# The three taps of a short convolution: from products with diagonal matrices on TensorE to f32 operations on ScalarE and VectorE

## What was changed

The diagonal matrices and sc_tail's products on TensorE are gone. PJ is kept in f32, not bf16. ScalarE makes the last tap from PJ into a new f32 buffer SCV (sc_tap), in its program directly ahead of the copies of the next block. VectorE adds the other two taps to SCV with one scalar_tensor_tensor each over 1024 positions, and multiplies by BJ once over 1024 positions. The semaphore that the merge waits for is now raised once for each block.

```diff
-    PH = nc.alloc_sbuf_tensor("PH", [128, NL, 4, 2], BF16)
+    PH = nc.alloc_sbuf_tensor("PH", [128, NL, 4, 2], F32)
...
-    PJ, BJ = [place(66 + 3 * i, [1026], BF16) for i in range(2)], [place(72 + 2 * i, [1024], BF16) for i in range(2)]
-    DGS = [place(76 + i, [3, 128], BF16) for i in range(2)]
+    PJ, BJ = [place(66, [1026], F32), place(78, [1026], F32)], [place(72 + 2 * i, [1024], BF16) for i in range(2)]
+    SCV = [place(52 + 4 * i, [1024], F32) for i in range(2)]
...
 # TensorE
-            def sc_tail(s, j):
-                for pt in range(2):
-                    ...
-                    for t3 in range(3):
-                        t = pe.e.matmul(PS[:, b, :], lhsT=DGS[j % 2][:, t3, :], rhs=PJ[j % 2][:, pt * 512 + t3:pt * 512 + t3 + 512],
-                                        start=t3 == 0, stop=t3 == 2)
-                    t.then_inc(sc_mm.h, sc_mm.inc(key))
...
-                                pe.wait_ge(sc_dve, (s, 3, 1, "u"))
+                                pe.wait_ge(sc_dve, (s, 3, "u"))
...
-                sc(s)
+                for j in range(4):
+                    sc_front(s, j)
...
 # ScalarE
+            def sc_tap(s, j):
+                l = s % 2
+                c = PV_SCW + j * 3 + 2
+                act.wait_ge(sc_dve, (s, j, 1, 2))
+                act.wait_ge(sc_dve, (s, j - 2, "u"))
+                act.e.activation(out=SCV[j % 2], in_=PJ[j % 2][:, 2:1026], func=AF.Copy, scale=PV[:, l, c:c + 1]
+                                 ).then_inc(sc_act.h, sc_act.inc((s, j, "tap")))
...
                 for j in range(4):
+                    sc_tap(s, j)
                     if j < 3:
                         sc_front(s, j + 1)
                     ln_silu(s, j)
...
 # VectorE, sc_front
-                for t3 in range(3):
-                    c = PV_SCW + j * 3 + t3
-                    dve.e.tensor_scalar(out=DGS[j % 2][:, t3, :], in0=ident_f, scalar1=PV[:, l, c:c + 1], scalar2=None, op0=ALU.mult)
...
 # VectorE, sc_tail
-                for pt in range(2):
-                    ...
-                    dve.e.tensor_tensor(out=AST[:, j, pt * 512:(pt + 1) * 512], in0=bank(("sc",) + key + ("u",)),
-                                        in1=BJ[j % 2][:, pt * 512:(pt + 1) * 512], op=ALU.mult
-                                        ).then_inc(sc_dve.h, sc_dve.inc(key + ("u",)))
+                dve.wait_ge(sc_act, (s, j, "tap"))
+                dve.wait_ge(sc_dve, (s, j, "h"))
+                dve.e.scalar_tensor_tensor(out=C, in0=P[:, 1:1025], scalar=PV[:, l, c + 1:c + 2], in1=C, op0=ALU.mult, op1=ALU.add
+                                           ).then_inc(sc_dve.h, sc_dve.inc((s, j, "c1")))
+                dve.wait_ge(sc_dve, (s, j, "c1"))
+                dve.e.scalar_tensor_tensor(out=C, in0=P[:, 0:1024], scalar=PV[:, l, c:c + 1], in1=C, op0=ALU.mult, op1=ALU.add
+                                           ).then_inc(sc_dve.h, sc_dve.inc((s, j, "c0")))
+                dve.wait_ge(sc_dve, (s, j, "c0"))
+                dve.wait_ge(sc_act, (s, j, 1, 0))
+                dve.e.tensor_tensor(out=AST[:, j, :], in0=C, in1=BJ[j % 2], op=ALU.mult).then_inc(sc_dve.h, sc_dve.inc((s, j, "u")))
```

More of the change, by code:

```diff
@@ L765, in sc_front @@
                     act.wait_ge(sc_mm, key + (0,))
-                    act.wait_ge(sc_dve, (s, j - 2, pt, "u"))
+                    act.wait_ge(sc_dve, (s, j - 2, "u"))
                     act.e.activation(out=BJ[j % 2][:, pt * 512:(pt + 1) * 512], in_=bank(("sc",) + key + (0,)), func=AF.Copy
@@ L984, in sc_front @@
                 P = PJ[j % 2]
-                dve.wait_ge(sc_mm, (s, j - 2, 1, "u"))
+                dve.wait_ge(sc_dve, (s, j - 2, "c0"))
+                dve.wait_ge(sc_act, (s, j - 2, "tap"))
                 if hf == 0:
@@ L1003, in sc_tail @@
             def sc_tail(s, j):
-                for pt in range(2):
-                    key = (s, j, pt)
-                    dve.wait_ge(sc_mm, key + ("u",))
-                    dve.wait_ge(sc_act, key + (0,))
-                    dve.e.tensor_tensor(out=AST[:, j, pt * 512:(pt + 1) * 512], in0=bank(("sc",) + key + ("u",)),
-                                        in1=BJ[j % 2][:, pt * 512:(pt + 1) * 512], op=ALU.mult
-                                        ).then_inc(sc_dve.h, sc_dve.inc(key + ("u",)))
+                l = s % 2
+                P, C = PJ[j % 2], SCV[j % 2]
+                c = PV_SCW + j * 3
+                dve.wait_ge(sc_act, (s, j, "tap"))
[8 more added lines that the diff above has]
+                dve.e.tensor_tensor(out=AST[:, j, :], in0=C, in1=BJ[j % 2], op=ALU.mult).then_inc(sc_dve.h, sc_dve.inc((s, j, "u")))
             def cf_taps(s):
```

## The computation

```python
def causal_dwconv(x, w, b=None):       # y[t] = sum_k w[k] x[t-K+1+k], one filter per channel
    ...

for l in range(L):                     # DEPTH = 2 layers, SEQ = 2048, D_MODEL = 1024
    h = rmsnorm(x, norm_mix_pre[l])
    proj = h @ w_in[l]
    (q, k, v, g_ret, sc_b, sc_c, sc_x, cf_a, cf_b, gate_logits) = jnp.split(proj, split_idx, axis=-1)
    ...                                             # y_ret: retention branch
    u = causal_dwconv(sc_c * sc_x, sc_conv_w[l])    # 3 taps, 512 channels
    y_sc = (sc_b * u) @ w_sc_out[l]
    ...                                             # y_cf: 31 taps, layernorm, silu, product
    gates = sigmoid(gate_logits).reshape(B, S, 3, D)
    merged = gates[:, :, 0] * y_ret + gates[:, :, 1] * y_sc + gates[:, :, 2] * y_cf
    x = x + rmsnorm(merged @ w_o[l], norm_mix_post[l])
    ...                                             # gated feed-forward with its own 3-tap convolution
```

## The kernel as it stood

| | before |
|---|---|
| time, median of 3 runs | 2612.15 us (2611.23 to 2725.23) |
| profiled execution, its own time | 2609.74 us |
| profiled execution, span of the slowest core | 2607.9 us |
| PE busy (matmuls) | 2313.7 us, 89% |
| DVE busy | 1291.1 us, 50% |
| ACT busy | 847.6 us, 32% |
| POOL busy | 549.8 us, 21% |
| share of PE in the chain that ended last | 77% |
| share of DVE in that chain | 8% |

### One profiled run, no edit

How to read it: one execution, slowest core, us unless ns; L and a number is a source line. 1 busy time by engine, 2 the same in 40 slices (tenths; PEclk the granted TensorE clock), 3 DMA queues, 4 the chain that set the end, 5 groups by cost and what they waited for, 6 DMA issues and landing times.

```text
span 2607.9 us, 32978 instructions; the slowest of 8 cores (2587.3 to 2607.9 us)
## 1 busy us (share of the span) xinstructions
PE 2313.7 (89%) x11668; PEld 1054.5 (40%) x11668; DVE 1291.1 (50%) x1950; ACT 847.6 (32%) x1289; POOL 549.8 (21%) x649
## 2 busy tenths in 40 slices
PE   2867999998976999999987789999899769998988
PEld 1333444444433444444433334444344334444433
DVE  2531545774543244777253234477736324457752
ACT  2123224542222422544212332254422233234431
POOL 1000103442101010444110110044421001024420
PEclk9988999999987999999998799999999879999999
DMA  7214333863121344465241324446602133435611
GB/s 183 50 34 84 73 71 55 142 114 54 39 55 42 73 83 77 86 125 103 92 120 43 65 55 73 82 95 119 109 13 65 33 83 58 82 71 105 112 34 57
DMA packets 53505, 202.74 MB, mean 78 GB/s; under 512 B 8544, under 2 KB 8544, under 8 KB 46176
## 3 DMA queue, kind: packets, MB, share of 16 engines
q0 software_dynamic: 31680, 153.11, 32.8%
q1 hardware_dynamic: 21664, 47.53, 6.0%
HBM read 328.07 MB, written 8.39 MB: 129 GB/s over the span
## 4 chain that ended last, share of the span: by engine, by line
PE 77%; DVE 8%; DMA 5%; ACT 4%; issue 3%; POOL 2%; SPq 2%; DVEq 0%; ACTq 0%; POOLq 0%
PE PS L632 23%; PE PS L583 12%; PE PS L676 12%; PE PS L536 6%; PE PS L502 6%; PE PS L595 6%; PE PS L396 4%; PE PS L611 3%; DMA arena<-arena 2%; ACT arena L751 2%; DMA X<-x 2%; SPq L1282 2%; DVE RS L951 2%; POOL SMALL L1184 1%; DVE SMALL L962 1%
## 5 line engine op out<-in xcount | busy, mean ns | idle before, releaser
L632 PE MATMUL PS<-HT,RING 128*128 128x512 bf16 x2816 | 619.4, 383 | 25.3 <-ACT HT L721 11.1
L632 PEld LDWEIGHTS PS<-HT,RING 128*128 128x128 bf16 x2816 | 276.5, 99 | 362.1 <-issue 39.5
L583 PE MATMUL PS<-HT,RING 128*128 128x512 bf16 x1536 | 362.9, 379 | 0.0
L676 PE MATMUL PS<-arena 128*128 128x512 bf16 x1408 | 313.6, 385 | 30.3 <-POOL arena L1240 20.8
L829 ACT ACTIVATE arena<-PS,PVt 128x1024 f32<-128x1024 f32 x176 | 195.8, 1114 | 301.8 <-PE PS L632 301.8
L1096 DVE SCALAR_TENSOR_TENSOR arena<-PS,PVt,arena 128x1023 f32<-128x1023 f32 x176 | 225.7, 1283 | 122.2 <-ACT FH L831 71.3
L1240 POOL TENSOR_TENSOR arena<-arena 128x1024 bf16<-128x1024 f32 x88 | 207.0, 2352 | 355.4 <-DVE arena L1099 175.1
L1060 DVE SCALAR_TENSOR_TENSOR arena<-arena,PS 128x512 f32<-128x512 f32 x192 | 132.0, 687 | 255.1 <-PE PS L595 236.5
L1170 POOL DMA_DIRECT2D RING<-wst x176 | 99.8, 571 | 717.6 <-PE PS L595 462.8
L1099 DVE SCALAR_TENSOR_TENSOR arena<-PS,PVt,arena 128x1022 f32<-128x1022 f32 x176 | 225.5, 1281 | 18.7 <-DVE arena L1096 0.5
L819 ACT ACTIVATE arena<-PS 128x512 f32<-128x512 f32 x192 | 113.7, 597 | 357.1 <-PE PS L583 349.0
(11 more groups left out here) (100 smaller groups left out, 2344.7 us busy)
## 6 DMA issues: line engine op xcount, KB each, us to landing
RING<-wst POOLq DMA_DIRECT2D x104, 512.0 KB, 6.3
RING<-wst POOLq DMA_DIRECT2D x32, 1152.0 KB, 8.6
RING<-wst POOLq DMA_DIRECT2D x24, 1024.0 KB, 8.6
arena<-wst POOLq DMA_DIRECT2D x44, 512.0 KB, 7.1
arena<-arena SPq DMA_DIRECT2D x256, 65.8 KB, 2.0
RING<-wst POOLq DMA_DIRECT2D x16, 768.0 KB, 15.0
X<-x SPq DMA_DIRECT2D x16, 512.0 KB, 4.7
out<-X SPq DMA_DIRECT2D x16, 512.0 KB, 2.6
```

What stands on the lines that cost most here:

```text
L583: t = pe.e.matmul(PS[:, b, :], lhsT=Wg[:, kc, br * 128:(br + 1) * 128], rhs=HT[:, kc, sl], start=kc == 0, stop=kc == 7)
L632: u = pe.e.matmul(PS[:, at[gv] + pt, :], lhsT=W[:, kc, gv * 128:(gv + 1) * 128], rhs=HT[:, kc, pt * 512:(pt + 1) * 512], start=kc == 0, st ...
L676: y = pe.e.matmul(PS[:, b + h, :], lhsT=ACTT[:, kc, t * 128:(t + 1) * 128], rhs=WD[:, kc, h * 512:(h + 1) * 512], start=kc == 0, stop=kc = ...
```

## Forecast, written ahead of the run

TensorE was taken to bound the short convolution, VectorE close behind at its end. Per stage 9.4 us wait + 1.4 us clock - 6.0 us gain = 4.8 us; four stages add 19 us to 2612: about 2630 us, range 2612 to 2645 us.

## On the chip

Change in run time: +1.3%.

The changed kernel is slower: its time over the time before is 1.0131, with a 95% interval of 1.0111 to 1.0151, so about 2646 us against 2612 us, 34 us more.

What follows compares the result with a forecast made beforehand.

Steps and rivals of the forecast that it cites:

- The gain: Short convolution, TensorE: 96 products removed, 5.7 us a stage, plus 0.31 us of waiting gone; 6.0 us a stage.
- an old wait: Merge's first product of branch 1: TensorE's 0.31 us wait for VectorE's last multiplication would go.
- The wait: End of each stage's short convolution: TensorE would wait for AST 7 to 11.7 us, 9.4 us in the middle.
- The middle: Last two tails, partial VectorE-GpSimd collision: AST ready about 296.5 us in the first stage, wait 9.4 us.
- The upper end: Last two tails, each losing up to 2.35 us to GpSimd: AST at 298.8 us at worst, wait 11.7 us.
- The clock: TensorE behind the wait: clock granted at 0.50 for over a microsecond, about 1.4 us lost per stage.
- The rival that the prediction named: VectorE's tails: SBUF-only additions run at twice the speed without collisions; about 2600 us; no separate chance given.
- Its wait of 3 us: End of the short convolution, under the rival: TensorE's wait shrinks to about 3 us.
- the view that tails under projections are hidden: Blocks 0 and 1: VectorE's added work hides under the next block's projections, but not at the end.

## Afterwards

### Why the prediction was right and where it was wrong

The change takes the three taps of a short convolution from TensorE and gives them to ScalarE and VectorE. It made the kernel 34 us slower, 2646 us against 2612 us (ratio 1.0131, interval 1.0111 to 1.0151). **The main cause:** in each of the four stages TensorE now waits 11.6 us, 46.4 us in all, for VectorE to finish the last two blocks of the convolution, where it waited 1.2 us in all before. Of the 11.6 us, 7.1 us are the length of VectorE's operations and 4.5 us come from their collisions with GpSimd: with GpSimd's product cut down to one column the wait was 28.4 us in all. With the merge's products that don't need the result put ahead of the wait, and VectorE's work unchanged, the wait fell to 15.3 us in all and the time of the stretch around it, from the first projection of the short convolution to the merge's second block of features, came back from 34 us to within 2 us of the kernel before.

The prediction had the direction and the mechanism: a gain on TensorE that is more than paid back at the end of each stage. It forecast 2630 us, with a range up to 2645 us, and the time came out just above that. Its sum was, per stage, 9.4 us of wait and 1.4 us of clock against a gain of 6.0 us, net 4.8 us. Measured, per stage:

- The gain. It counted 96 products at 0.237 us, 5.7 us a stage, and 0.3 us of an old wait. The part of the stage ahead of the wait became 5.2 us shorter (48.36 to 43.17 us), so the gain was about 0.5 us less. The 0.237 us is a group's busy time over its count, and from start to start TensorE's products are 0.216 us apart in long runs.
- The wait. It worked out 7 us without any collision between VectorE and GpSimd and 11.7 us with a full collision in each of the two tails, and took the middle, 9.4 us. The middle was the failed step: the wait was 11.5 to 11.9 us in every stage, and 7.1 us when GpSimd's product was cut down to one column. The upper end came out partly by luck: it allowed 2.35 us for each collision, of which 1.9 us were measured, and it left out that ScalarE's copy for the last block comes 0.6 us late. The collision isn't a matter of chance. VectorE's layernorm step of a block, ln_center, releases GpSimd's product and is followed at once on VectorE by the tail, the new operations of the block. So the product queues behind the tail's first addition and the second addition behind the product, in all 16 tails: 3.18 us instead of 1.28 us. An order that a program fixes shouldn't have been averaged. The trace before showed one such stand in full: the last ln_center took 2.46 us and ended 1.08 us after GpSimd's product (286.45 + 2.46 us against 285.48 + 2.35 us).
- The clock. It put 1.4 us on the clock, citing the stretch behind a wait of 6.8 us elsewhere in the kernel before. The row it cited, 1.5 us at 0.50, gives 0.75 us of that; the next window, 2 us at 0.68, gives the rest:

  ```profile
  610.00:612.00 2.00, 2.00 (x8) 0.73 (x6) 0.00 (x0) 0.00 (x0) 0.00 (x0) 0.68 0.67 131
  ```

  Behind the changed kernel's longer wait the granted clock was 0.50 for some 6 us in the first stage, and the products there lost 2.9, 2.6, 2.3 and 2.2 us in the four stages, 10 us in all. With needless products in the wait the clock was 1.00 and 10.4 us of the stretch came back. This term was mis-sized by about 1.1 us a stage.

So the net is 11.3 - 5.2 + 2.5 = 8.6 us a stage, 34 us in four, where 11.3 us is the mean growth of the part that holds the wait. The forecast was 19 us. Of the 15 us between, the averaged collision, with the late copy that follows from it, makes about 9 us, the clock 4 us and the gain 2 us.

The rival that the prediction named, that additions with all operands in SBUF would run twice as fast and collide with nothing, was wrong in both: free of GpSimd they took 1.28 us for 1024 elements, as the additions that read PSUM do. Its wait of 3 us didn't follow either: four additions at half of 1.28 us take 2.6 us off 7 us, which leaves 4.4 us. Blocks 0 and 1 bore out the view that tails under projections are hidden: with only the last two blocks back on TensorE the wait was 2.1 us in all and the stretch, from the first projection into the merge, 7.5 us shorter than before, although the two blocks on VectorE still collided. Whether that makes the whole kernel faster stays open, since its ratio was 1.0003 (0.9968 to 1.0038).

Two pages of the Trainium skill bear on this. "SBUF — State Buffer", section "SBUF: two separate sides", says that VectorE and GpSimd share a pair of ports under an exclusive lock, which an operation of VectorE with two SBUF inputs competes for against one of GpSimd that reads SBUF, and that the loser stands still for the whole of the other's instruction. By that rule the two would take turns, and the trace agrees: GpSimd's product took 3.21 instead of 2.35 us, and the second addition ended 1.08 us after it. "TensorE: Matmul & The Clock Gate", Part 1, says that an idle array runs at half its clock and a busy one at the full clock; the windows agree, 0.50 behind the wait and 1.00 when the wait was filled.

### What to carry to other kernels

Work taken off a busy engine is a gain only where the engine that takes it has something to hide it under; look at the last block of such a loop by itself, since there the whole chain of the new operations stands between TensorE and its next work, and put products that don't need the result ahead of the wait. Where an operation of VectorE with all its inputs in SBUF follows one that releases a GpSimd operation, count the collision in full; here it cost 1.9 us each time. Add to each wait of TensorE what its clock loses behind it, taken from a wait of like length.

### What the runs showed of the hardware

- A GpSimd operation on a single column can stand for an addition's whole length: cut to 128x1 elements, GpSimd's product took 1058 ns on average. It started 0.2 to 0.5 us into VectorE's first addition and ended 0.05 us after it, in all 16 tails (the first stage's third: 284.09 + 1.10 us against 283.87 + 1.28 us). The addition kept its 1.28 us.
- The time that the clock stays at half behind a wait isn't fixed: with nearly equal waits (11.5 to 11.9 us) the four stages lost between 2.2 and 2.9 us on the slowest core, and on another core one stage lost 1.3 us (14.24 us for its last part, against 12.99 us before). Behind waits of 3.7 to 4.1 us, with the gates done first, the 16 products that followed took 4.9 to 6.6 us, and on one core in one stage 3.6 us, which is the full clock.
